# Feed-forward input products of two layers as seven block products instead of eight

**Trace summary.** The page is one execution under the profiler, slowest core; times in us unless marked ns, Lnnn a source line. Parts: engine busy times, 40 slices in busy tenths (PEclk is TensorE's granted clock), DMA queues, the critical chain, the costliest instruction groups (busy, mean ns, idle before and its releaser), DMA issues.

```text
span 1894.7 us, 37142 instructions
## 1 busy us (share of the span) xinstructions
PE 1734.1 (92%) x17006; PEld 1587.5 (84%) x17006; DVE 799.9 (42%) x1141; ACT 588.0 (31%) x985; POOL 64.5 (3%) x81
## 2 busy tenths in 40 slices
PE   7999998789688999999997999878878999999995
PEld 6677777679577999999997999665467999999994
DVE  3456224655435444134434465442135442244433
ACT  4225024333444321222113322445345121221122
POOL 0000015110000000000000000100000000000000
PEclk9999999999888999999999999989988999999998
DMA  8221130020333343555421521444642322332211
GB/s 297 74 75 45 61 103 4 3 59 4 122 94 117 109 143 130 197 167 161 135 81 52 196 67 35 136 134 130 172 133 58 95 67 64 106 88 83 62 47 50
DMA packets 208877, 187.38 MB, mean 99 GB/s; under 512 B 14040, under 2 KB 199512, under 8 KB 207568
## 3 DMA queue, kind: packets, MB, share of 16 engines
q1 hardware_dynamic: 205472, 170.74, 29.3%
q0 software_dynamic: 3248, 14.26, 2.2%
HBM read 170.72 MB, written 41.13 MB: 112 GB/s over the span
## 4 chain that ended last, share of the span: by engine, by line
PE 64%; ACT 4%; DVE 3%; issue 1%; POOL 0%; DVEq 0%; ACTq 0%; POOLq 0%
PE banks L771 52%; PE banks L1355 3%; PE banks L1115 2%; ACT arena L1651 2%; PE banks L736 1%; PE banks L1313 1%; PE banks L1222 1%; PE banks L1282 1%; PE banks L1240 1%; PE banks L1384 1%; DVE arena_r L2229 0%; DVE arena L2253 0%; ACT arena_r L1791 0%; DVE arena L2273 0%; ACT arena L1720 0%
## 5 line engine op out<-in xcount | busy, mean ns | idle before, releaser
L771 PE MATMUL banks<-arena_r 128*128 128x288 f32 x7440 | 993.0, 295 | 12.9 <-DVE arena_r L2242 12.9
L771 PEld LDWEIGHTS banks<-arena_r 128*128 128x128 f32 x7440 | 987.9, 189 | 15.0 <-issue 13.1
L2229 DVE TENSOR_TENSOR arena_r<-ring,arena_r 128x2048 fp32r<-128x2048 f32 (+2 forms) x84 | 166.8, 1987 | 212.8 <-ACT arena_r L1791 212.8
L1791 ACT ACTIVATE arena_r<-ring 128x2048 fp32r<-128x2048 f32 (+2 forms) x84 | 139.9, 1668 | 196.0 <-PE banks L771 195.9
L722 PE MATMUL banks<-arena,ring 128*128 128x288 f32 (+2 forms) x808 | 199.3, 408 | 0.9 <-ACT mkt L1511 0.7
L722 PEld LDWEIGHTS banks<-arena,ring 128*128 128x128 f32 (+2 forms) x808 | 150.5, 187 | 48.6 <-issue 1.0
L1115 PE MATMUL banks<-consts,arena 128*128 128x128 f32 (+3 forms) x548 | 82.8, 294 | 43.4 <-DVE arena L2276 12.8
L1115 PEld LDWEIGHTS banks<-consts,arena 128*128 128x128 f32 (+3 forms) x548 | 62.7, 152 | 65.5 <-DVE arena L2276 13.3
L1458 ACT ACTIVATE arena<-banks 128x576 f32<-128x576 f32 (+1 forms) x65 | 42.0, 648 | 223.8 <-PE banks L771 108.2
L2309 DVE TENSOR_TENSOR qmem<-banks,qmem 128x576 f32<-128x576 f32 x44 | 33.3, 757 | 164.8 <-PE banks L771 164.7
L1651 ACT ACTIVATE arena<-banks 128x512 f32<-128x512 f32 (+3 forms) x142 | 69.7, 525 | 95.5 <-PE banks L1115 62.6
(11 more groups left out here) (240 smaller groups left out, 1570.2 us busy)
## 6 DMA issues: line engine op xcount, KB each, us to landing
ring<-in_w_ffn_in SPq DMA_DIRECT2D x88, 512.0 KB, 5.1
ring<-in_w_ffn_out SPq DMA_DIRECT2D x32, 704.0 KB, 4.5
out<-in_cache_win_g SPq DMA_DIRECT2D x16, 1016.0 KB, 7.3
ring<-in_a_w_in SPq DMA_DIRECT2D x10, 1024.0 KB, 5.0
arena<-in_cache_win_g SPq DMA_DIRECT2D x80, 128.0 KB, 4.9
arena<-in_cache_mem SPq DMA_DIRECT2D x16, 512.0 KB, 4.8
arena<-in_cache_win_g SPq DMA_DIRECT2D x16, 512.0 KB, 5.2
out<-in_cache_win_g SPq DMA_DIRECT2D x8, 1008.0 KB, 7.6
```

The costliest lines, as they stand in the source:

```text
L771: last = mm(banks[:, s + a, 0:HALF], w[i][:, k, c0:c0 + P], x[j][:, k, a * HALF:(a + 1) * HALF], start=(k == 0 and m == 0), stop=(k == nk ...
L1791: last = f(hi[:, 0:nk * w], ring[:, n % RING, 0:nk * w], ACT.Copy)
L2229: last = v.tensor_tensor(lo, ring[:, n % RING, 0:nk * w], hi.bitcast(F32), ALU.subtract)
```

**Old kernel.**

- time, median of 3 runs: 1914.75 us (1906.55 to 1922.79)
- profiled execution: 1896.52 us, span 1894.7 us
- TensorE (PE) matmul busy: 1734.1 us, 92% of the span
- VectorE (DVE) busy: 799.9 us, 42%
- ScalarE (ACT) busy: 588.0 us, 31%
- GpSimd (POOL) busy: 64.5 us, 3%
- mean granted TensorE clock: 0.968 of full speed

**Task.**

```python
f = rms_norm(h, W['g_pre_ffn'][l]) @ W['w_ffn_in'][l]           # 1024 -> 2 x 2816
f = (jax.nn.silu(f[..., :D_FF]) * f[..., D_FF:]) @ W['w_ffn_out'][l]
h = h + rms_norm(f, W['g_post_ffn'][l])
```

**Modification.** Twenty of the 22 units of a layer (all but the first two) become blocks. A block regards its unit's weights as a 2 x 2 matrix of blocks (gate or up columns by lower or upper half of the input channels), and the stream as 2 x 2 (half of the channels by half of the rows), and makes the 2 x 2 result from seven products of sums and differences (the Winograd form of Strassen's scheme) where the plain form has eight. Each of the seven is 4 x 3 = 12 matmuls of 288 columns, in a PSUM bank of its own. The sums of the weights are made in place in the ring by GpSimd, four instructions of 128 x 512 a block; the sums of the stream once a layer, by VectorE and GpSimd. The high and low parts of weights and sums are made in five pieces a block. VectorE puts the results together with seven additions of 128 x 288, ScalarE copies the first product. The norm's factor is put on the gate by GpSimd, and on the up side at the end, on the output tiles. The stream `h` is written to memory at the start of the feed-forward and read back behind its last block, since its place holds the parts of the stream's sums; the constants and the memory keys and values lend their place too.

```diff
@@ -29,6 +29,8 @@
...
 LEVELS = 6
+PLAIN = 2
@@ -139,14 +141,18 @@
...
+    ffn_in_end, block_at, TILES_IN = [], [], []
...
     def add_ffn(l):
         w1 = I["w_ffn_in"][l].rearrange("(k p) (s n) -> p k s n", p=P, s=2)
         for half in range(2):
             for u in range(half * HF, (half + 1) * HF):
-                add(w1[:, :, :, u * P:(u + 1) * P], KD, 2 * P, 2, split=True)
+                plain = u < PLAIN
+                if not plain:
+                    block_at.append(len(units))
+                add(w1[:, :, :, u * P:(u + 1) * P], KD, 2 * P, 2 if plain else 0, split=plain)
                 ffn_in_end.append(tiles)
+            TILES_IN.append(tiles)
             for c in range(0, D, P):
                 add(rows(I["w_ffn_out"][l])[:, half * HF:(half + 1) * HF, c:c + P], HF, P, 1, split=True)
 
@@ -258,6 +280,36 @@
...
+        QX = KQ * HALF
+        carry0 = CONSTS["carry"][0]
+        t1_parts, t2_parts = [[at_r(A_H + (2 * i + j) * QX, KQ, HALF) for j in range(2)] for i in range(2)]
+        t4_parts = [mkvt_r[:, 0:QX].rearrange("p (a b) -> p a b", a=KQ),
+                    consts_r[:, carry0:carry0 + QX].rearrange("p (a b) -> p a b", a=KQ)]
+        assert carry0 + QX <= CONSTS["ids"][0]
+        p1_copy = mkvt[:, QX:QX + HALF]
+        u2, u4 = [state[:, :, :, :].rearrange("p a c v -> p (a c v)")[:, i * HALF:(i + 1) * HALF] for i in range(2)]
+        up = arena[:, A_RSTD:A_RSTD + T]
+
+        def weights_of(g, q, j):
+            if g == 1:
+                return w_parts[0][j][:, 0:1024].rearrange("p (k n) -> p k n", k=KD)
+            if g == 2:
+                last = blocks_of(q // BLOCKS, int(q % BLOCKS >= HF - PLAIN))[-1]
+                o = 1024 + 512 * ((last - q + 1) % 2)
+                return w_parts[0][j][:, o:o + 512].rearrange("p (k n) -> p k n", k=KQ)
+            return w_parts[1][j][:, (g - 3) * 1024:(g - 2) * 1024].rearrange("p (k n) -> p k n", k=KQ)
+
@@ -558,7 +619,12 @@
...
+            def stream_back(l):
+                sp.wait_ge(product[6], BLOCKS * (l + 1))
+                sp.dma_start(flat(h), h_scratch).then_inc(h_back, 16)
@@ -617,7 +684,9 @@
...
                     slid_rows(*CACHE_ROWS[n - split_at[5]])
                 if n >= RING:
-                    if n - RING in split_at:
+                    if n - RING in block_at:
@@ -670,6 +739,39 @@
...
+            def weight_sums(q):
+                w = block_ring(q)
+                a11, a21, a12, a22 = w[:, 0:KQ, 0:P], w[:, 0:KQ, P:2 * P], w[:, KQ:KD, 0:P], w[:, KQ:KD, P:2 * P]
+                pool.wait_ge(up_w_lo, q + 1)
+                nc.gpsimd.tensor_tensor(a22, a21, a22, ALU.add).then_inc(sum_made, 1)
+                nc.gpsimd.tensor_tensor(a21, a11, a21, ALU.subtract).then_inc(sum_made, 1)
+                pool.wait_ge(gate_w_lo, q + 1)
+                pool.wait_ge(sum_made, 4 * q + 2)
+                nc.gpsimd.tensor_tensor(a11, a22, a11, ALU.subtract).then_inc(sum_made, 1)
+                pool.wait_ge(sum_made, 4 * q + 3)
+                nc.gpsimd.tensor_tensor(a12, a12, a11, ALU.subtract).then_inc(sum_made, 1)
+
+            def gate_by_norm(l, q):
+                u = q - BLOCKS * l + PLAIN
+                pool.wait_ge(c12_made, q + 1)
+                nc.gpsimd.tensor_tensor(gate[:, u % 2, :], gate[:, u % 2, :], rstd, ALU.mult).then_inc(gate_normed, 1)
+
+            def feed_forward(l):
+                for k in range(KD):
+                    pool.wait_ge(h_ready, 2 * KD * l + k + 1)
+                    pool.dma_start(h_scratch[:, k * T:(k + 1) * T], h[:, k, :]).then_inc(h_saved, 16)
+                pool.wait_ge(t_raw, 3 * (l + 1))
+                x21 = y[:, KQ:KD, 0:HALF]
+                nc.gpsimd.tensor_tensor(x21, x21, y[:, KQ:KD, HALF:T], ALU.subtract).then_inc(t4_raw, 1)
+                for half in range(2):
+                    qs = blocks_of(l, half)
+                    weight_sums(qs[0])
+                    for q in qs:
+                        if q < qs[-1]:
+                            weight_sums(q + 1)
+                        gate_by_norm(l, q)
+
+            feed_forward(0)
             pool.wait_ge(h_ready, 2 * KD)
             pool.dma_start(h_scratch, flat(h)).then_inc(h_saved, 16)
 
@@ -1358,18 +1461,76 @@
...
+            def block_products(l, half, q, norm):
+
+                unit[0] += 1
+                qs = blocks_of(l, half)
+                n_tiles = TILES_IN[2 * l + half]
+
+                def of_product(m, lhs, rhs):
+                    bank = product_bank(q, m)
+                    if 7 * (q - qs[0]) + m < 8:
+                        bank_pair_free(bank // 2, n_tiles, norm)
+                    elif m:
+                        pe.wait_ge(product_read[m - 1], q)
+                    else:
+                        pe.wait_ge(product_read[6], q - 1)
+                    for k in range(KQ):
+                        for i, j in ((0, 0), (1, 0), (0, 1)):
+                            last = mm(banks[:, bank, 0:HALF], lhs(i, k), rhs(j, k), start=(k == i == j == 0), stop=(k == KQ - 1 and j == 1))
+                    last.then_inc(product[m], 1)
+
+                def weights(g, c0, k0=0):
+                    w = [weights_of(g, q, i) for i in range(2)]
+                    return lambda i, k: w[i][:, k0 + k, c0:c0 + P]
+
+                def stream(k0, c0):
+                    return lambda j, k: x_parts[j][:, k0 + k, c0:c0 + HALF]
+
+                def sums_of_stream(parts):
+                    return lambda j, k: parts[j][:, k, :]
+
+                first = half == 0 and q == qs[0]
+                pe.wait_ge(gate_w_lo, q + 1)
+                of_product(0, weights(1, 0), stream(0, 0))
+                pe.wait_ge(sums_lo, 2 * q + 1)
+                if first:
+                    pe.wait_ge(t_lo, 4 * l + 1)
+                of_product(1, weights(3, 0), sums_of_stream(t2_parts))
+                of_product(2, weights(1, 0, KQ), stream(KQ, 0))
+                pe.wait_ge(sums_lo, 2 * q + 2)
+                if first:
+                    pe.wait_ge(t_lo, 4 * l + 2)
+                of_product(3, weights(4, P), sums_of_stream(t1_parts))
+                if first:
+                    pe.wait_ge(t_lo, 4 * l + 4)
+                of_product(4, weights(3, P), stream(0, HALF))
+                of_product(5, weights(4, 0), stream(KQ, HALF))
+                pe.wait_ge(up_w_lo, q + 1)
+                of_product(6, weights(2, 0), sums_of_stream(t4_parts))
+
             def feed_forward(l, norm, new_x):
...
-                            if not (half == 0 and u == 1 and c == 0):
-                                project_parts(w, c * P, x_parts, KD)
+                    qs = blocks_of(l, half)
+                    for q in qs:
+                        block_products(l, half, q, norm)
                     for c in range(KD):
-                        project_parts(take_parts(), 0, f_parts, HF, new_f=None if c else KF * l + half * HF)
+                        w = take_parts()
+                        if c == 0:
+                            pe.wait_ge(c21_made, qs[-1])
+                            pe.wait_ge(p1_copied, qs[-1] + 1)
+                        elif c < 3:
@@ -1784,7 +1945,12 @@
...
                 act.wait_ge(weights_in[n % RING], landed(n))
-                if s >= 2:
+                if s in OUT_FIRST:
+                    act.wait_ge(product[6], blocks_of(*OUT_FIRST[s])[-1])
+                    act.wait_ge(product[2], blocks_of(*OUT_FIRST[s])[-1] + 1)
+                elif s in OUT_SECOND:
+                    act.wait_ge(product[5], blocks_of(*OUT_SECOND[s])[-1] + 1)
+                elif s >= 2:
                     act.wait_ge(tile_ready, units[split_at[s - 2]][3])
                 hi, g = w_parts[s % 2][0], gain_of(s)
@@ -1799,13 +1965,88 @@
...
+            def high_gate_w(l, half, q):
+                qs = blocks_of(l, half)
+                n = block_at[q]
+                act.wait_ge(weights_in[n % RING], landed(n))
+                if q == qs[0]:
+                    act.wait_ge(tile_ready, units[split_at[ffn_split(l) + (PLAIN + KD - 2 if half else 0)]][3])
+                else:
+                    act.wait_ge(product[2], q)
...
+            def high_sums(l, half, q, part):
+                if q == blocks_of(l, half)[0]:
+                    act.wait_ge(tile_ready, TILES_IN[2 * l + half])
+                else:
+                    act.wait_ge(product[5 if part else 4], q)
+                act.wait_ge(sum_made, 4 * q + 3 + part)
+                f(weights_of(3 + part, q, 0), block_ring(q)[:, part * KQ:(part + 1) * KQ, :], ACT.Copy).then_inc(sums_hi, 1)
...
+            def high_sums_of_stream(l, first):
+                if first:
+                    act.wait_ge(t_raw, 3 * (l + 1))
+                    act.wait_ge(h_saved, 16 * (2 * KD + 2 if l else KD + 1))
+                    f(t2_parts[0], y[:, KQ:KD, HALF:T], ACT.Copy).then_inc(t_hi, 1)
+                    f(t1_parts[0], y[:, 0:KQ, 0:HALF], ACT.Copy).then_inc(t_hi, 1)
+                else:
```

(231 more changed lines are left out.)

60 lines of the change are left out of this document (51 added, 9 removed).

**Outcome.** Change in run time: +2.4%.

| | before | after |
|---|---|---|
| median | 1910.65 us (1902.25 to 1922.79, 4 runs) | 1957.89 us (1955.48 to 1959.12, 4 runs) |
| ratio | | 1.0241, 95% interval 1.018 to 1.0301 |
| profiled execution | 1896.52 us, span 1894.7 us | 1958.46 us, span 1956.7 us |

The kernel became 47 us slower, 2.4% (interval 1.8 to 3.0%).

What follows compares the result with a forecast made beforehand. TensorE was taken to bound the feed-forward; -62 (matmuls) + 24 (halves' ends) + 19 (layers' starts) + 3 (second half's start, extra scaling) + 12 (slow matmuls) = -4 us, forecast 1910 us, range 1876 to 1952.

Steps and rivals of the forecast that it cites:

- the pauses at the seams: Ends of halves and starts of layers, where work is added: 24 us and 19 us of TensorE idle.
- GpSimd has about 7 us and VectorE about 9 us of work, so both fit: Inside a block of 84 matmuls, 10.9 us: both engines' work was claimed to fit beside the matmuls.
- the chain from the fourth product to the next block's second: Between blocks: addition, low gate weights, GpSimd's sum, high part, low part; about 5.7 us of the 6.2 us available.
- a case of a 12 us period with 1950 us: GpSimd's 512-element sums take 1.8 us, not 1.35; 40 blocks lose 1 us each; chance of slower by over 1%: 0.33.
- The pause at a half's end: Last gate's scaling, SiLU, product and its high part precede the first output weights: some 5.9 us idle, four times, 24 us.
- The start of a layer: Parts of the stream's sums and first block's weights, some 12 us of VectorE, partly covered: about 9.5 us twice, 19 us.
- six pauses: Slow matmuls after idle stretches, 18 taking 4.38 us instead of 2.38: up to 12 us in total.
- the price of layer 0, 0.130 us: Time per matmul in layer 0's feed-forward, 389.1 / 2992, taken as the worth of each matmul left out.
- the 62 us: Feed-forward saving: 12 matmuls less in each of 40 units, 480 x 0.130 us removed.

**Why the prediction was wrong.**

The prediction was 1910 us, no change, from 1876 to 1952; measured were 1957.89 against 1910.65 us, slower by 2.4%.

**Main cause.** In the change, GpSimd's tensor instructions and VectorE's with two inputs in SBUF do not run at the same time. By their times alone a block holds 6.6 us of the one and 5.9 us of the other, 12.5 us in a row, and in full swing the blocks came every 12.33 us, where TensorE needs 11.1. Before, a unit took 12.5 us of TensorE's time in layer 0 and 12.8 in layer 1. So of the 12 matmuls that a block saves, 1.6 us, all but 0.2 to 0.5 us come back as TensorE waiting, and the pauses at the seams (the ends of halves and the starts of layers), which the prediction had counted, stood against very little. With GpSimd's instructions cut into small pieces, 5.0 us a block by their times alone, the period fell to 11.14 us and the time by 49.6 us to 1908.28 us; with one of GpSimd's four sums cut to an eighth, one on which the next block's second product does not wait, it fell to 11.62 us and 1936.54 us. Both runs leave out a part of the computation.

**The step that failed.** "GpSimd has about 7 us and VectorE about 9 us of work, so both fit" into a block of 10.9 us of matmuls: each sum is right (GpSimd 6.6 alone; VectorE 5.9 with two SBUF inputs and 7 x 0.45 = 3.1 from PSUM), but 7 and 9 beside each other in 10.9 us need two engines that do not wait for one another. The same holds for the chain from the fourth product to the next block's second, "about 5.7 us of the 6.2 us": each of its pieces was about as long as said, but its first came late, as VectorE stood behind GpSimd. In the block read from the trace the fourth product's last matmul ended at 720.3 us and the addition that reads it began at 722.2 us (the gate-by-up product took 1.51 us on the mean instead of 0.76, the second low part of the sums 2.08 instead of 1.24). The prediction had a case of a 12 us period with 1950 us, and said that GpSimd's sums would have to take 1.8 us for it. The size was almost right and the reason wrong: alone they take 1.30 us, and only the second of the four took 1.83, as it stood behind VectorE's product.

**Could it have been seen?** Yes, in the trace of the kernel before, though not in the rows that the prediction used. There VectorE starts nine instructions of 128 x 384 with two SBUF inputs (L2018) while a GpSimd instruction of 1.00 us (L666) runs. Each of them ends 0.41 or 0.42 us behind it, and they take 0.82 us on the mean, where the same size beside no GpSimd instruction (L2095) takes 0.56:

```profile
L2018 DVE TENSOR_TENSOR arena<-arena,consts 128x384 f32<-128x384 f32 x9 | 7.4, 819 | 0.3
...
L2095 DVE TENSOR_TENSOR arena<-arena 128x384 f32<-128x384 f32 x9 | 5.0, 558 | 0.3
```

The Trainium skill has it too, in "SBUF — State Buffer", "Who interferes with whom": a VectorE instruction with two SBUF inputs contends with a GpSimd instruction that reads SBUF, one with at most one SBUF input, outside VectorE's two-port modes, does not, and who starts first has the shared pair of ports for the whole instruction. The trace of the change agrees in all three, but for about 0.14 us that each instruction takes less behind the other than alone: the product ended 0.61 us behind the sum that ran as it was entered, the sum that came next ended 1.17 us behind the product, and an addition from PSUM took its 0.44 us in the middle of GpSimd's scaling.

**A mere shift does not help.** With GpSimd's first two sums held back until VectorE's product was done, the product took 0.75 us again, but the two VectorE instructions behind it took 1.31 and 1.94 us; the period was 12.4 us, the time 1958.87 us. That is what one queue does, and what a chain with one unlucky collision would not do.

**The seams were nearly right.** The pause at a half's end was put at 5.9 us and measured at 5.6, four times. With the output weights split inside the last block the time fell by 31.0 us, to 1926.94; 22.4 us of pauses and 7.6 us of slow matmuls behind them make 30 of it. The start of a layer was put at 9.5 us without work and measured at 12, of which about 4 us again are VectorE waiting for GpSimd: with GpSimd's work in pieces the longer of the two pauses there was 4.6 us instead of 9.0.

**The slow matmuls behind a pause: the price was right, the count was not.** The prediction gave 12 us for six pauses, 2 us each. In one layer, behind the pauses, 12 matmuls took 3.15 us instead of 1.75 and 60 took 10.51 instead of 8.24, and 64 and 52 matmuls ran in 10 us where 77 do in full swing, the last with 0.6 us of the pause still in it. The granted clock was 0.79, 0.77, 0.84 and 0.69 of full speed in the stretches with these matmuls, so partly 1.2 GHz. That is 1.4 + 2.3 + 1.7 + 2.7 = 8 us, 2 us each, but four pauses a layer and not three, since a layer's start has two: 16 us. (The 2 us came from 18 matmuls of 4.38 us against 2.38; the 2.38 leave out what runs under the matmuls before. Like for like 18 take 2.76 us, so that row gave 1.6.)

**The sum with what was measured.** From the first matmul of a layer's feed-forward to the matmuls behind its last output tile, layer 0 took 424.8 us before and 453.8 after, layer 1 433.8 and 453.2. That is 29 + 19 = 48 us, close to the 47 between the medians. It is made up of -63 (240 matmuls at 0.130 and 240 at 0.133) + 22 (ends of halves) + 24 (starts of layers) + 4 (starts of second halves) + 16 (slow matmuls) + 27 (32 pauses of 0.85 us between blocks) + 2 (the extra scaling at the layers' ends) = +32, and two estimates. The 42 pauses are counted from the end of a matmul, 0.295 us behind its start, where the next follows at 0.133 in full swing: 42 x 0.16 = 7 us more. And the matmuls left in layer 0, which followed each other at 0.130 us before, did so at 0.133 after: some 7 us net of a gain of 1 us in layer 1. Together +46. The prediction took the price of layer 0, 0.130 us, for both layers; that cost it under 1 us.

With the seams at the halves' ends closed and GpSimd's work cut to almost nothing, the kernel took 1880.16 us, 31 us under the kernel before. Of the other half of the 62 us, 18 us were PE's waits at the starts of layers and second halves, and about 8 us the slow matmuls behind them (12 took 3.10 us and 60 took 10.97 in one layer).

**Open.** The mechanism is read from start and end times of instructions, not from a port. Small pieces of GpSimd's hardly blocked VectorE; that a piece can hold it up only for its own 0.2 us would explain it, but is argued and not tested. Why the matmuls of layer 0 followed each other at 0.130 us in the profiled execution of before, and those of layer 1, and of both layers after, at 0.133, is not known. How much of the saving a version with all of the computation would keep was not tried beyond the early output weights.

**What to carry to other kernels.**

Before work is given to GpSimd beside a busy VectorE, add its time to that of VectorE's instructions that read two SBUF tiles, as one queue, and compare the sum (here 12.5 us) with the period of the stage (11.1); two shares that fit one by one are no argument. And search the trace of the kernel as it is for a place where the two engines already meet. VectorE's instructions that read PSUM and at most one SBUF tile, and ScalarE's, were not in that queue here: beside GpSimd's scaling an addition from PSUM took its 0.44 us and a ScalarE copy of 128 x 1024 its 1.06. So moving work there may be worth more than moving it in time, which gained nothing; it was not tried. And where TensorE is the bound, price each new seam as its pause plus the slow matmuls behind it, here 5.6 us and about 2.

**What the runs showed that was not expected.**

GpSimd's instructions of 128 x 16 follow each other at about 0.19 us (ten in 1.93 us), so five of them delay nearly as long as one of 512 elements (1.0 against 1.30 us) and block VectorE far less: its second low part took 1.23 us beside such pieces and 2.08 beside GpSimd's one large instruction. And the short products, 12 matmuls each in a bank of its own, cost nothing in density: they follow each other at 0.133 us, as the matmuls of the longer tiles did in layer 1 before.
